# The eight pieces of k's and of v's projection, two by two in the even slots of an eight-core block kernel

## The chip, the cores and the metric

The program runs on the eight cores of one Trainium2 chip, with one launch. Each core computes 128 of the 1024 output rows and recomputes whatever of the earlier rows it needs, so the cores do the same work on shifted windows and exchange nothing. The metric is the device time of the slowest core in microseconds (us). Before the change three runs took 1152.73, 1153.26 and 1154.66 us, median 1153.26 us.

## What is computed

One residual block on x of 1024 x 1024 in f32: a token mixing with two branches, a cross-attention into 256 memory tokens, and a SwiGLU feed-forward. The change lies in the token mixing. Cut to what matters there:

```python
h = rms_norm(x, g_pre_mix[l]);  proj = h @ w_in[l]
# branch a, RWKV-7, 16 heads of 64
z = p + (token_shift(p) - p) * shift_mix          # gives r, k, v and three small inputs
decay = exp(-exp(w_log));  a = sigmoid(iclr_base + za @ iclr_up)
kk = k * key_norm_scale, normalised per head;  k = k * (1 + (a - 1) * key_iclr_scale)
S_t = S_{t-1} diag(w_t) - (S_{t-1} kk_t)(kk_t * a_t)^T + v_t k_t^T ;  y_t = S_t r_t
# branch b, attention over the own chunk of 64 and the 8 before it, 16 heads of 64
s = q k^T * scale + rel_bias ;  out = softmax(s) v
```

## The kernel before

**Tiling.** The 1024 channels are taken in eight pairs of heads (128 channels each). An outer loop of ten iterations, numbered 0 to 9, works on several pairs at once: iteration i projects the inputs of pair i, runs the chunked recurrence (the scan) and the attention of pair i - 1, and carries the state of pair i - 2 through its chunks, one short step after the other. Iterations 1 to 7 hold all of this; in iteration 1 the state's steps are still missing.

**The projections.** Each pair has six weight blocks: k, v, ak, r, aq, av (ak, aq and av are the attention's). Precision is kept by splitting: a weight block is copied by ScalarE into a rounded high half (L816, function `split`), GpSimd subtracts it from the raw block to get the low half (L475), and each of the eight 128-row contraction steps is then three matmuls (L554, L555, L556). k and v are computed for the whole window of 1024 columns, two banks of 512, so one contraction step is six matmuls of 512 columns. Such a step is called a piece: k0 to k7, v0 to v7. ak and av are cut in four pieces of two steps, r and aq in two.

**The slots.** Each iteration has 28 slots (0 to 27). Tables of (slot, name) say what stands in a slot; `steps_at` builds from them, for one iteration, the list by slot, and all five engine programs walk through the same lists, each doing its own part of a step. Within a slot the order on TensorE is: the scan's stage of that slot (L706 for stage A in slot 0, L717 for stage B in slot 1), then the state's step `seq` (L672), then transposes and attention steps, then the projection's pieces from `OF_NEXT`. The short steps around the pieces are, with their slots:

- `seq1` 1, `seq2` 2, `seq3` 4, `seq4` 7, `seq5` 9, `seq6` 12, `seq7` 15: each multiplies the state in bank 0, and VectorE's L1075 must have read the result before the next step may use the bank or the state.
- `TV0` 2, `TV1` 4, `TB0` 7, `TB1` 9, `TQ0` 13, `TQ1` 15: four transposes each into bank 1 (L663), copied out by ScalarE (L913).
- `up0` 3, `up1` 5: decay and rate of the pair, banks 0 and 1 (L611), taken out by ScalarE through Sigmoid (L842, L843).
- `avT` 6 (L623), `sc0` 8 and `sc1` 14 (scores of one head each, L630 and L631), `pT0` 10 and `pT1` 16 (transposes of the probabilities, L635), `out0` 12 and `out1` 18 (L642), `bon` 11 (L619), `own` 12 (L651), `kk` 13 (L616).

All these short steps share banks 0 and 1. k goes to banks 2 and 3, v to 4 and 5. So between two short steps that write the same bank lies a round trip over ScalarE or VectorE, and the pieces are what TensorE does meanwhile.

**The other engines.** What ScalarE does for a projection, it does at the last piece: scale both banks of k or v (L857), then split the next weight block but one (L816). VectorE's part is in tables of its own and in the same slots: `shift k` in slot 8, `shift v` in slot 16 (L1025, L1026), and the steps of a triangular inverse, spread over the slots by `LEVELS_AT` (pairs of L1128 and L1130). The softmax goes sc0 (TensorE), L1053 (VectorE, slot 8), L902 (ScalarE, slot 8), L1110 (VectorE, slot 9), L945 (ScalarE, slot 9), pT0 (TensorE, slot 10); the second head takes slots 14, 15 and 16. GpSimd also adds the mask to the attention's bias (L481) when its DMA, issued by ScalarE at L809, has landed.

Every engine works through its own program in order. Each step waits for semaphores `filled` and `emptied`, one pair for each bank, whose values are counted out from the tables by `count_products`.

After the ten iterations a tail does the gates, the output projection, the cross-attention and the feed-forward. It uses none of these tables.

Of the kernel before, what the change touches and what calls it, by code (L numbers as in the profile page):

```python
# [103 lines left out]
OF_LAST = [(6, "avT"), (8, "sc0"), (10, "pT0"), (11, "bon"), (12, "out0"), (14, "sc1"), (16, "pT1"), (18, "out1")]  # L104
OF_UP = [(3, "up0"), (5, "up1")]
OF_UP_FIRST = [(8, "l0"), (13, "up0"), (15, "up1")]
OF_NEXT = [(n, f"k{n}") for n in range(8)] + [(13, "kk")] + [(8 + n, f"v{n}") for n in range(8)]
OF_NEXT += [(16 + n, f"ak{n}") for n in range(4)] + [(20, "r0"), (21, "r1"), (22, "aq0"), (23, "aq1")]
OF_NEXT += [(24 + n, f"av{n}") for n in range(4)]
OF_GATE = [(24, "l1"), (25, "l2")]  # L110
# [30 lines left out]
def steps_at(i):  # L141
# [10 lines left out]
    if i < PAIRS:  # L152
        found += [(slot, name, i) for slot, name in OF_NEXT]
    by_slot = {}
# [1623 lines left out]
```

## Time and profile before

| | |
|---|---|
| three runs, median | 1153.26 us |
| the profiled execution, device time | 1154.68 us |
| its span on core 0, the slowest | 1152.6 us |
| spans of the eight cores | 1137.2 to 1152.6 us |
| TensorE busy, share of the span | 923.1 us, 80% |
| VectorE, ScalarE, GpSimd busy | 559.7, 529.9, 292.6 us |
| iteration 4, from its stage A to that of iteration 5 | 388.59 to 481.11 us |

The profile is of one execution. A timeline row gives the start in us from the span's beginning, the duration in us, engine, line, operation, what is written from what, the shape and the count; a bracket at its end says how long the engine had been idle before it and what released it. TensorE's matmuls are pipelined, so their recorded durations overlap: six of a piece start 0.23 us apart and last 0.39 us each. The ends of matmuls are modelled. The granted clock is 1.00 for TensorE's higher level (2.4 GHz) and 0.50 for its lower one (1.2 GHz).

### The profile page before, as it was taken

What the parts mean: (1) busy time and instruction counts of PE and PEld (TensorE: products, weight loads), DVE (VectorE), ACT (ScalarE), POOL (GpSimd) and SP (SyncE); (2) the same over time, 40 slices, a digit from 0 to 9 for tenths busy, and PEclk for the clock granted to TensorE, in tenths of its full rate; (3) what the DMA queues carried; (4) which work ended last, traced back from release to release, by engine and by line L of the source; (5) the groups of instructions that cost most, each with busy time, mean ns of one, the idle gap of its engine ahead of it and who ended that gap; (6) DMA issues with size and microseconds to landing.
All of it is one profiled execution on the core that took longest, in us unless ns stands there. A gap on an engine that the chain in (4) does not pass through costs nothing. (4 is left out here: it accounts for less than half of the span.)

```text
span 1152.6 us, 21052 instructions; the slowest of 8 cores (1137.2 to 1152.6 us)
## 1 busy us (share of the span) xinstructions
PE 923.1 (80%) x8766; PEld 746.6 (65%) x8766; DVE 559.7 (49%) x1105; ACT 529.9 (46%) x804; POOL 292.6 (25%) x140
## 2 busy tenths in 40 slices
PE   3795879978988978988978998867875676569977
PEld 2665659658757757856856966846763464349965
DVE  3220651652553464364184265254234876428876
ACT  6253553544345345254354354434323465328765
POOL 0217117117016214413512611702500500000000
PEclk9897999999989989989999998977987988669989
DMA  6312212101211211310211210221307988038993
GB/s 207 107 36 65 75 43 70 55 32 65 64 40 48 79 33 41 97 33 30 83 58 30 66 31 31 65 74 32 92 2 217 321 257 308 17 100 267 324 328 141
DMA packets 37933, 117.09 MB, mean 102 GB/s; under 512 B 4144, under 2 KB 5184, under 8 KB 37712
## 3 DMA queue, kind: packets, MB, share of 16 engines
q1 hardware_dynamic: 31360, 101.07, 27.4%
q10 hardware_dynamic: 6480, 14.69, 4.4%
q8 instruction: 70, 1.15, 0.5%
q14 instruction: 23, 0.19, 0.1%
HBM read 115.17 MB, written 5.82 MB: 105 GB/s over the span
## 5 line engine op out<-in xcount | busy, mean ns | idle before, releaser
L554 PE MATMUL banks<-act_hi,w_hi 128*128 128x512 f32 (+2 forms) x736 | 278.2, 378 | 28.4 <-POOL w_lo L475 13.1
L475 POOL TENSOR_TENSOR w_lo<-w_raw,w_hi 128x1024 fp32r<-128x1024 f32 x57 | 136.0, 2387 | 470.7 <-ACT w_hi L816 470.7
L555 PE MATMUL banks<-act_lo,w_hi 128*128 128x512 f32 (+2 forms) x736 | 253.5, 344 | 0.0
L556 PE MATMUL banks<-act_hi,w_lo 128*128 128x512 f32 (+2 forms) x736 | 253.0, 344 | 0.0
L554 PEld LDWEIGHTS banks<-act_hi,w_hi 128*128 128x128 f32 x736 | 147.2, 200 | 60.3 <-issue 30.7
L1531 DVE TENSOR_TENSOR tail_w_low<-tail_w_ring,tail_w_high 128x1024 fp32r<-128x1024 f32 (+1 forms) x130 | 144.9, 1132 | 52.9 <-ACT tail_w_high L1426 47.9
L1426 ACT ACTIVATE tail_w_high<-tail_w_ring 128x1024 fp32r<-128x1024 f32 (+1 forms) x130 | 120.0, 928 | 76.2 <-PE banks L1317 33.2
L556 PEld LDWEIGHTS banks<-act_hi,w_lo 128*128 128x128 f32 x736 | 146.1, 198 | 12.6
L555 PEld LDWEIGHTS banks<-act_lo,w_hi 128*128 128x128 f32 x736 | 147.7, 201 | 9.4 <-issue 2.1
L1315 PE MATMUL banks<-tail_w_high,tail_act_high 128*128 128x352 f32 (+1 forms) x216 | 83.7, 388 | 25.0 <-DVE tail_w_low L1531 22.8
L1128 DVE TENSOR_TENSOR lane_products<-a_lanes,inverse_lanes 128x126 f32<-128x126 f32 (+22 forms) x248 | 83.5, 337 | 6.7
L1075 DVE SCALAR_TENSOR_TENSOR state<-banks,chunk_decay,chunk_add 128x64 f32<-128x64 f32 x112 | 31.4, 280 | 111.5 <-PE banks L672 111.5
L1316 PE MATMUL banks<-tail_w_high,tail_act_low 128*128 128x352 f32 (+1 forms) x216 | 80.2, 371 | 0.0
L1317 PE MATMUL banks<-tail_w_low,tail_act_high 128*128 128x352 f32 (+1 forms) x216 | 79.7, 369 | 0.0
L1130 DVE TENSOR_TENSOR inverse_lanes<-inverse_lanes,lane_products 128x126 f32<-128x126 f32 (+22 forms) x248 | 65.0, 262 | 8.5
L1315 PEld LDWEIGHTS banks<-tail_w_high,tail_act_high 128*128 128x128 f32 x216 | 43.6, 202 | 37.7 <-DVE tail_w_low L1531 20.9
L816 ACT ACTIVATE w_hi<-w_raw 128x1024 fp32r<-128x1024 f32 x57 | 60.1, 1055 | 0.0
L672 PE MATMUL banks<-state,chunk_map 64*64 64x64 f32 x416 | 36.4, 253 | 18.6 <-DVE state L1075 7.0
L672 PEld LDWEIGHTS banks<-state,chunk_map 64*64 64x64 f32 x416 | 21.9, 140 | 41.3 <-DVE state L1075 12.2
L635 PE MATMUL banks<-consts,probs 128*128 128x128 f32 x80 | 15.8, 343 | 40.6 <-ACT bt_tok L913 34.8
L888 ACT ACTIVATE probs<-banks 128x320 f32<-128x320 f32 x16 | 6.1, 435 | 91.4 <-PE banks L556 91.4
L1317 PEld LDWEIGHTS banks<-tail_w_low,tail_act_high 128*128 128x128 f32 x216 | 43.6, 202 | 4.5
(263 smaller groups left out, 1469.5 us busy)
## 6 DMA issues: line engine op xcount, KB each, us to landing
tail_w_ring<-in_units SPq DMA_DIRECT2D x70, 512.0 KB, 11.2
w_raw<-in_wblocks SPq DMA_DIRECT2D x59, 512.0 KB, 3.7
tail_w_ring<-in_ffn_units SPq DMA_DIRECT2D x64, 352.0 KB, 7.8
bias_scratch<-ext_scratch SPq DMA_DIRECT2D x8, 640.0 KB
bias<-bias_scratch ACTq DMA_DIRECT2D x16, 320.0 KB, 3.0
x_tok<-in_x_win SPq DMA_DIRECT2D x8, 512.0 KB, 12.0
tail_gain_rows<-in_g_rows ACTq DMA_DIRECT2D x7, 512.0 KB, 14.9
inverse_lanes<-in_inv_start ACTq DMA_DIRECT2D x8, 256.0 KB, 2.7
```

The lines of the kernel that those rows point to most:

```text
L475: tt(wlo[:, b % SPLITS], raw[:, b % RAWS], whi[:, b % SPLITS].bitcast(F32), ALU.subtract).then_inc(w_lo, 1)
L554: mm(bank[to][:, 0:width], whi[:, s, kt], e.hi[:, kt, cols], start=kt == 0, stop=False)
L555: mm(bank[to][:, 0:width], whi[:, s, kt], e.lo[:, kt, cols], start=False, stop=False)
L556: last = mm(bank[to][:, 0:width], wlo[:, s, kt], e.hi[:, kt, cols], start=False, stop=kt == KT - 1)
L816: go(whi[:, b % SPLITS], raw[:, b % RAWS], ACT.Copy).then_inc(w_hi, 1)
L1128: tt(W, each(A_lane[:, s, s + 1:], pairs), row, ALU.mult).then_inc(inv, 1)
L1130: tt(T_lane[:, s + 1:, 0:pairs], T_lane[:, s + 1:, 0:pairs], W, ALU.subtract).then_inc(inv, 1)
L1315: mm(to, hi, w_high, start=kt == first, stop=False)
L1316: mm(to, lo, w_high, start=False, stop=False)
L1317: last = mm(to, hi, w_low, start=False, stop=kt == last_kt)
L1426: go(whi[:, k % SPLIT_RING, 0:width_of(u)], ring[:, u % RING, 0:width_of(u)], ACT.Copy).then_inc(w_hi, 1)
L1531: tt(wlo[:, k % SPLIT_RING, part], ring[:, u % RING, part], whi[:, k % SPLIT_RING, part].bitcast(F32), ALU.subtract).then_inc(w_lo, 1)
```

## The change

One line of the tables. Piece n of k stood in slot n and stands in slot 2 (n // 2): k0 and k1 in slot 0, k2 and k3 in slot 2, and so on to k6 and k7 in slot 6. Piece n of v stood in slot 8 + n and stands in slot 8 + 2 (n // 2), so that v7 is in slot 14. The odd slots 1 to 15 keep their short steps and have no piece.

```diff
-OF_NEXT = [(n, f"k{n}") for n in range(8)] + [(13, "kk")] + [(8 + n, f"v{n}") for n in range(8)]
+OF_NEXT = [(2 * (n // 2), f"k{n}") for n in range(8)] + [(13, "kk")] + [(8 + 2 * (n // 2), f"v{n}") for n in range(8)]
 OF_NEXT += [(16 + n, f"ak{n}") for n in range(4)] + [(20, "r0"), (21, "r1"), (22, "aq0"), (23, "aq1")]
```

TensorE, slots 12 to 14 of iteration 1, before: a piece's six rows are L554, L555, L556 twice; L663 is TQ0, L616 is kk, L630 and L631 are sc1.

```order
L663 MATMUL banks<-consts,kq 128x128 x4
L616 MATMUL banks<-kk_cm,consts 128x512 x2
L554 MATMUL banks<-act_hi,w_hi 128x512
L555 MATMUL banks<-act_lo,w_hi 128x512
L556 MATMUL banks<-act_hi,w_lo 128x512
L554 MATMUL banks<-act_hi,w_hi 128x512
L555 MATMUL banks<-act_lo,w_hi 128x512
L556 MATMUL banks<-act_hi,w_lo 128x512
L630 MATMUL banks<-att_k,att_q 128x512
L631 MATMUL banks<-att_k,att_q 128x128
```

And now, from v5 in slot 12:

```order
L554 MATMUL banks<-act_hi,w_hi 128x512
L555 MATMUL banks<-act_lo,w_hi 128x512
L556 MATMUL banks<-act_hi,w_lo 128x512
L554 MATMUL banks<-act_hi,w_hi 128x512
L555 MATMUL banks<-act_lo,w_hi 128x512
L556 MATMUL banks<-act_hi,w_lo 128x512
L663 MATMUL banks<-consts,kq 128x128 x4
L616 MATMUL banks<-kk_cm,consts 128x512 x2
L630 MATMUL banks<-att_k,att_q 128x512
L631 MATMUL banks<-att_k,att_q 128x128
```

v5 stood between kk and sc1; it now stands ahead of TQ0, and sc1 follows kk directly.

ScalarE, slots 6 to 8 of iteration 1, before: L898 ends the copies of avT, L913 is TB0's copy, L857 scales k, L816 splits the weight block ak, L902 is the exponential of sc0.

```order
L898 ACTIVATE att_v_tok<-banks 128x128
L913 ACTIVATE bt_tok<-banks 128x512
L857 ACTIVATE k_cm<-banks,one_minus 128x512 x2
L816 ACTIVATE w_hi<-w_raw 128x1024
L902 ACT_TABLE_LOAD
L902 ACTIVATE probs,att_small<-probs,att_small 128x640
```

And now:

```order
L898 ACTIVATE att_v_tok<-banks 128x128
L857 ACTIVATE k_cm<-banks,one_minus 128x512 x2
L816 ACTIVATE w_hi<-w_raw 128x1024
L913 ACTIVATE bt_tok<-banks 128x512
L902 ACT_TABLE_LOAD
L902 ACTIVATE probs,att_small<-probs,att_small 128x640
```

k7 is in slot 6, and with it its scaling and the split; TB0's copy of slot 7 comes behind them.

ScalarE, slots 14 to 16 of iteration 1, before: L902 is the exponential of sc1, L945 the scaling of the probabilities, L913 TQ1's copy, L857 scales v, L816 splits r, L897 begins the copies of pT1.

```order
L902 ACTIVATE probs,att_small<-probs,att_small 128x640
L809 DMA bias<-bias_scratch 128x640
L945 ACTIVATE probs<-probs,att_small 128x640
L913 ACTIVATE kq_tok<-banks 128x512
L857 ACTIVATE h_own<-banks,one_minus 128x512 x2
L816 ACTIVATE w_hi<-w_raw 128x1024
L897 ACTIVATE probs_T<-banks 128x512
```

And now:

```order
L902 ACTIVATE probs,att_small<-probs,att_small 128x640
L809 DMA bias<-bias_scratch 128x640
L857 ACTIVATE h_own<-banks,one_minus 128x512 x2
L816 ACTIVATE w_hi<-w_raw 128x1024
L945 ACTIVATE probs<-probs,att_small 128x640
L913 ACTIVATE kq_tok<-banks 128x512
L897 ACTIVATE probs_T<-banks 128x512
```

The scaling of v and the split stand ahead of L945 and of TQ1's copy and no longer behind them. VectorE's program is in the same order as before.

## Rows read from the trace of the kernel before

**Rows 1.** Span and mean granted TensorE clock, of the slowest core.

```profile
core 0: 1152.6 us, clock 0.909
```

**Rows 2.** TensorE's waits: line waited for; us in total, times, longest.

```profile
PE banks L635 <- ACT bt_tok L913: 34.8, 7, 5.6
...
PE banks L554 <- POOL w_lo L475: 13.1, 2, 11.0
```

**Rows 3.** Timeline of TensorE, slots 1 to 6 of iteration 4.

```profile
391.26 1.16 PE L717 MATMUL banks<-kt,kq 64*64 64x64 f32 x64
...
392.47 0.50 PE L554 MATMUL banks<-act_hi,w_hi 128*128 128x512 f32 x1
...
394.06 0.33 PE L672 MATMUL banks<-state,chunk_map 64*64 64x64 f32 x4
...
396.30 1.13 PE L611 MATMUL banks<-mem_k,lora_up 64*128 64x512 f32 x4
...
399.60 0.33 PE L672 MATMUL banks<-state,chunk_map 64*64 64x64 f32 x4 [0.59 <-ACT decay L842]
...
402.14 1.13 PE L611 MATMUL banks<-mem_k,lora_up 64*128 64x512 f32 x4
...
404.79 0.74 PE L623 MATMUL banks<-consts,probs 128*128 128x128 f32 x5
```

**Rows 4.** Timeline of VectorE in iteration 4.

```profile
392.50 1.23 DVE L1145 TENSOR_TENSOR b_lower<-banks,consts 128x1024 f32<-128x1024 f32 x1 [6.29 <-PE banks L717]
...
411.60 2.46 DVE L1128 TENSOR_TENSOR lane_products<-a_lanes,inverse_lanes 128x128 f32<-128x128 f32 x1
...
416.13 1.51 DVE L1130 TENSOR_TENSOR inverse_lanes<-inverse_lanes,lane_products 128x135 f32<-128x135 f32 x1
...
417.68 0.29 DVE L1128 TENSOR_TENSOR lane_products<-a_lanes,inverse_lanes 128x126 f32<-128x126 f32 x1
```

**Rows 5.** Timeline of ScalarE in iteration 4.

```profile
404.01 0.68 ACT L843 ACTIVATE mem_v<-banks,par 128x512 f32<-128x512 f32 x1
...
409.25 1.26 ACT L857 ACTIVATE k_cm<-banks,one_minus 128x512 f32<-128x512 f32 x2 [0.83 <-PE banks L556]
...
410.40 1.06 ACT L816 ACTIVATE w_hi<-w_raw 128x1024 fp32r<-128x1024 f32 x1
...
437.86 0.83 ACT L945 ACTIVATE probs<-probs,att_small 128x640 f32<-128x640 f32 x1 [0.93 <-DVE att_small L1110]
...
446.58 0.58 ACT L913 ACTIVATE kt_tok<-banks 128x512 f32<-128x512 f32 x1
```

**Rows 6.** Timeline of TensorE, slots 8 to 18 of iteration 4.

```profile
409.09 1.12 PE L630 MATMUL banks<-att_k,att_q 64*128 64x512 f32 x2
...
419.81 1.30 PE L635 MATMUL banks<-consts,probs 128*128 128x128 f32 x5 [5.55 <-ACT bt_tok L913]
...
425.83 1.31 PE L642 MATMUL banks<-probs_T,att_v_tok 128*64 128x128 f32 x10
...
429.90 1.96 PE L616 MATMUL banks<-kk_cm,consts 128*128 128x512 f32 x4 [0.73 <-issue]
...
433.35 1.09 PE L630 MATMUL banks<-att_k,att_q 64*128 64x512 f32 x2
...
439.27 0.74 PE L635 MATMUL banks<-consts,probs 128*128 128x128 f32 x5 [0.78 <-ACT kq_tok L913]
...
447.21 2.08 PE L642 MATMUL banks<-probs_T,att_v_tok 128*64 128x128 f32 x10 [2.46 <-ACT kt_tok L913]
```

**Rows 7.** Timeline of GpSimd in iteration 4.

```profile
411.54 2.38 POOL L475 TENSOR_TENSOR w_lo<-w_raw,w_hi 128x1024 fp32r<-128x1024 f32 x1 [18.60 <-ACT w_hi L816]
...
415.81 1.68 POOL L481 TENSOR_TENSOR bias<-bias,att_mask 128x640 f32<-128x640 f32 x1 [1.89 <-DMA bias<-bias_scratch]
```

**Rows 8.** Two stretches of 1 us; the number before the DMA share is TensorE's granted clock.

```profile
417.00:418.00 1.00, 0.00 (x0) 0.00 (x0) 0.94 (x2) 0.00 (x0) 0.49 (x1) 0.50 0.01 4
...
448.00:449.00 1.00, 1.00 (x7) 0.89 (x5) 0.19 (x1) 0.00 (x0) 0.67 (x1) 0.50 0.00 0
```

## The prediction

> **What bounds the kernel now.** I read the span and clock of the cores first [rows 1]: core 0 sets the time, and the sum below is made on its span of 1152.6 us, in an execution of 1154.7 us. That is 1.4 us above the median of the three runs, 1153.3 us. The page gives TensorE 80% busy, the next engine 49%. So in the ten iterations TensorE's program sets the pace, and a change counts as far as it adds to or takes from TensorE's idle time or its time at the lower clock. Then came the list of TensorE's waits [rows 2]: the largest in the iterations is pT0 (L635) on ScalarE's copy of TB1, seven times, 34.8 us in all, so 5.0 us in each of iterations 1 to 7. Last came the timelines of one iteration, the fourth [rows 3 to 7]. The reader is to see there how the pieces lie in the round trips. From up0 to seq3, 3.30 us pass (396.30 to 399.60), and seq3 has still waited 0.59 us for ScalarE, with k3 in between. From kk to sc1, 3.45 us pass (429.90 to 433.35), and v5 fills what kk leaves of them.
>
> **What the change moves.** The same instructions run on every engine. A piece lasts about 1.45 us: k1 starts at 392.47 and the next step at 394.06, 1.59 us with the hand-over [rows 3]. Moving a piece ahead of a short step costs its length where the piece filled a round trip, and gains as much where TensorE waited in the gap that it goes to. The eight places in order, for an iteration from 2 to 7:
>
> 1. *k1, seq1 to seq2.* seq2 needs the state from VectorE, which does L1145 first (1.23 us, behind stage B) [rows 4]. Stage B starts at 391.26, seq2 at 394.06 [rows 3]. With k1 ahead of stage B the same chain starts 1.45 us later and k1 covers nothing: +1.4 us. Iteration 1 has no seq steps and pays nothing here.
> 2. *k3, up0 to seq3.* The 3.30 us are ScalarE's and stay. k3 no longer fills 1.45 of them: +1.4 us.
> 3. *k5, up1 to avT.* avT starts 2.65 us after up1 (402.14 to 404.79) and needs both banks; L843, the second of ScalarE's two sigmoids, starts at 404.01 and lasts 0.68 [rows 3, 5]. avT waits for that: +1.4 us.
> 4. *k7, TB0 to sc0.* Here two things meet. k7 no longer covers TB0's copy, and on ScalarE this copy now stands behind k's scaling and the split. From k7's end, about 0.1 us before sc0's start at 409.09 [rows 6], to the scaling 0.25 us, the two scalings 1.15 (409.25 to 410.40), the split 1.0 (1.06 in its row), TB0's copy 0.6 (as the copy in 446.58) [rows 5]: with a hand-over of 0.1, sc0 starts 3.1 us after k7. It was 0.1 us, but seq4 and TB0 (0.7 us) stood ahead of k7. So +2.3 us.
> 5. *v1, sc0 to pT0.* Both pieces between the two steps stay between them, so the cover is the same. The chain was 10.72 us (409.09 to 419.81), 5.55 of it waiting [rows 6], and it passes through VectorE's queue. There L1128 took 2.46 us at 411.60 and L1130 took 1.51 at 416.13 [rows 4]; the next one, of nearly the same size, took 0.29 at 417.68. The first ended with GpSimd's subtraction (411.54, 2.38 us), the second with GpSimd's bias (415.81, 1.68 us) [rows 7]. The subtraction now follows a split that comes before sc0, so it is over when the softmax reaches that queue. That would take 2.2 us off. The bias stays tied to sc0 by its DMA. I expect about 9.2 us where the bias still catches one of the steps ahead of L1110, and 7.8 where it comes too late. This iteration has 5.55 us of wait against a mean of 5.0, so I take 1.3 us off, with 0.6 and 2.9 as ends.
> 6. *v3, pT0 to out0.* 6.02 us (419.81 to 425.83) [rows 6], with TensorE at the lower clock at first: 0.50 at 417 us [rows 8]. A shorter wait leaves less of it, and v3 now covers the pT copies: −0.4 us, between 0 and −1.6.
> 7. *v5, kk to sc1.* The 3.45 us are two passes of f32 and VectorE's L1047 behind them. v5 leaves: +1.4 us. It hides nothing where it goes, as kk waits for TQ0's copy in either order (the 0.73 us idle before it [rows 6]).
> 8. *v7, sc1 to pT1 to out1.* The two pieces stay between sc1 and pT1, but ScalarE scales v and splits r before it scales the probabilities. From sc1: 1.3 us for itself (1.09 in its first row), 2.9 for two pieces, 0.25, 1.15 for the scalings (as from 409.25 to 410.40), 1.0 for the split, 0.75 for L945 (0.83 in its row), 0.5 for TQ1's copy, 0.1: 7.9 us. It was 5.92 (433.35 to 439.27) [rows 5, 6], of which 0.78 was a wait: +2.0 us, and a wait of nearly 3 us ahead of pT1. Behind pT1 ScalarE is 1.1 us sooner at the copies, because the scalings and the split no longer stand there. So the logarithm and root, and TK0's copy at 446.58, are sooner by as much, and out1's wait of 2.46 us shrinks to 1.4: −1.1 us.
>
> The granted clock comes on top. Behind the idle 2.46 us ahead of out1 it was 0.50 at 448 us [rows 8], and out1's ten matmuls took 2.08 us against 1.31 in out0 [rows 6]. The ak piece behind them suffered too. I put this at 1.6 us, and it goes with a wait of 1.4: −1.6 us. Waits of 0.59, 0.73 and 0.78 us had no such effect. The new waits are about 1.5 (place 1), 2.0 and 0.25 (2), 1.5 (3), 2.3 (4), 1.5 (7) and 3 us (8). Those of 2 us and more (places 2, 4, 8 and the one left at 5) may lower the clock in some iterations. Behind place 4 and place 8 a later wait absorbs part of it, so I take +1.0 us in all, between 0 and 4.
>
> Sum for an iteration from 2 to 7: 1.4 + 1.4 + 1.4 + 2.3 − 1.3 − 0.4 + 1.4 + 2.0 − 1.1 − 1.6 + 1.0 = 6.5 us, six times 39. Iteration 1 without place 1: 5.1. In iteration 0 the pieces of v come ahead of up1 on ScalarE too, so the sigmoids that start the chain to GpSimd's products are about 1.4 us later; TensorE waits at its end for a low half, one of the two waits of 13.1 us in all [rows 2]: +1.4. Iterations 8 and 9 and the tail have no such pieces. Together +45 us: 1154.7 + 45 = 1199.7 on the profiled execution, 1198 on the median.
>
> **A rule weighed, at place 5.** In the rows both slowed VectorE instructions read two tensors from SBUF, and both ended when GpSimd's instruction did. The Trainium skill, GPSIMD Engine Reference, section "8. Key points", says that GpSimd shares its SBUF interfaces with VectorE, with contention for instructions that have two SBUF inputs or run in a 2-port mode. By that rule the scalings and shifts, which read a bank, run on beside the moved subtraction, and the full 2.9 us come off; by the row of 416.13 the bias catches the queue again and 1.3 come off. Seven iterations times 1.6 us is 11 us between the two.
>
> **Rivals.**
>
> *A, the releases outweigh the covers: faster.* VectorE's queue freed of the subtraction, and ScalarE freed behind pT1, would remove pT0's 5.0 us, out1's 2.5, and 1.6 + 1.3 of lower clock behind them: 10.4 us an iteration. Against it stand the sure costs 4 × 1.4 + 2.3 + 2.0 = 9.9. It would give −0.5 × 7 = −4 us, 1150 us. It decides where both waits go below about 0.2 us. The bias, still tied to sc0, and TK0's copy, which leaves 1.4 us of out1's wait by place 8, speak against it. 3%.
>
> *B, no change.* The short steps would have to be released earlier than I read, so that only k7's and v7's places cost (4.3 us) and places 5, 6 and 8 give back 4.4. Seq3's wait with k3 in place speaks against it. 1153 us, 2%.
>
> *C, no new lower clock and the full gain at place 5.* 6.5 − 1.0 − 1.6 − 0.6 = 3.3 us an iteration, +24 us, 1177 us. For it: no wait under 1 us lowered the clock. Against it: 2.46 us did. 18%.
>
> *D, the clock falls at most of the new waits.* Three more periods of about 1.6 us, not absorbed, so 3.8 us more an iteration: +27 us, 1225 us. For it: four of the new waits are 2 us long or more, and 2.46 us lowered the clock. Against it: behind places 4 and 8 TensorE waits anyway. The Trainium skill, TensorE: Matmul & The Clock Gate, section "Loop structure matters more than you think", says that the loop nest decides whether matmuls stay warm and asks for them back to back; here each odd slot breaks the row, which is this rival's side. 17%.
>
> The forecast holds 60%. That the change doesn't do what it says is excluded by the order shown above.
>
> **The numbers.** 1198 us, the likeliest case. The range 1176 to 1222 takes in C and most of D. About 0.2% (2.3 us) is what a measurement of this kernel can tell from no change: faster 3% (A), within it 2% (B), slower 95%.
>
> **What would show it.** In the profile after: an idle time of about 1.5 us before seq2 behind L1075, of about 2 us before seq3 behind L842, of 1.5 us before avT behind L843, of over 2 us before L630 behind L913 of bt_tok and of 1.5 us behind L1047. L635 should wait about 3 to 4.5 us for bt_tok and about 3 us for kq_tok. L1128 should take 0.3 us behind L1053, and L642 should wait near 1.4 us. The distance from one stage A to the next should be near 99 us, not 92.5. The prediction is wrong if the steps of banks 0 and 1 don't wait in odd slots, if pT0's wait vanishes, or if the granted clock moves by more than the terms above.

## The result: slower, and the profile after

The changed kernel took 1204.75 us (median of four runs, 1200.14 to 1209.85), the kernel before 1153.44 us. The ratio is 1.0371, with a 95% interval of 1.0313 to 1.0429. The ratios here, and the traces, leave out runs in which one die (four cores) was longer at a lower clock than the other, or which lay 1.5% above the fastest of their kernel; of the changed kernel they keep 1192.53 and 1200.14 us, with a mean of 1196.3, while the medians take in the others. The forecast was 1198 us, range 1176 to 1222.

The view of spans and clocks answers to [rows 1]:

```profile
core 0: 1170.3 us, clock 0.922
...
core 3: 1198.4 us, clock 0.902
...
core 5: 1152.7 us, clock 0.931
...
core 7: 1191.8 us, clock 0.903
```

Before, the eight spans lay between 1137.2 and 1152.6 us. Now they lie between 1152.7 and 1198.4, although the cores do the same work. Core 5 needs what core 0 needed before; core 3 needs 46 us more. A longer span goes with a lower mean clock.

TensorE's waits on core 3 (us in total, times, longest) answer to [rows 2]:

```profile
PE banks L635 <- ACT kq_tok L913: 19.6, 7, 3.2
...
PE banks L635 <- ACT bt_tok L913: 19.3, 6, 3.7
...
PE banks L672 <- DVE state L1075: 15.5, 22, 1.4
...
PE banks L630 <- issue: 15.4, 8, 2.4
...
PE banks L554 <- POOL w_lo L475: 13.7, 2, 12.1
...
PE banks L672 <- ACT decay L842: 13.0, 6, 2.2
...
PE banks L623 <- ACT decay L842: 10.6, 7, 1.5
...
PE banks L630 <- DVE kk_cm L1047: 10.5, 7, 1.5
...
PE banks L642 <- ACT kt_tok L913: 8.4, 5, 2.2
```

The same list of the kernel before had for these lines:

```profile
PE banks L642 <- ACT kt_tok L913: 17.5, 7, 2.8
...
PE banks L672 <- DVE state L1075: 7.0, 16, 1.4
...
PE banks L635 <- ACT kq_tok L913: 5.2, 7, 0.8
...
PE banks L672 <- ACT decay L842: 3.5, 6, 0.6
```

The wait for bt_tok has fallen from 34.8 us to 19.3, and out1's for kt_tok from 17.5 to 8.4. In their place the waits of pT1 for kq_tok, of seq2 for VectorE's state and of seq3 for ScalarE's sigmoid (L842) have grown, and three are new: avT behind the sigmoids, sc0 (L630 behind "issue") and sc1 behind L1047.

The next view is TensorE's timeline of iteration 4 on core 5, where the clock did little (a bracket gives the idle time ahead of the row and what ended it). It answers to [rows 3, 6]:

```profile
402.13 0.33 PE L672 MATMUL banks<-state,chunk_map 64*64 64x64 f32 x4 [1.42 <-DVE state L1075]
...
409.05 0.48 PE L672 MATMUL banks<-state,chunk_map 64*64 64x64 f32 x4 [2.17 <-ACT decay L842]
...
416.89 0.74 PE L623 MATMUL banks<-consts,probs 128*128 128x128 f32 x5 [1.52 <-ACT decay L842]
...
423.27 1.09 PE L630 MATMUL banks<-att_k,att_q 64*128 64x512 f32 x2 [2.03 <-issue]
...
430.84 0.74 PE L635 MATMUL banks<-consts,probs 128*128 128x128 f32 x5 [2.45 <-ACT bt_tok L913]
...
434.93 1.30 PE L642 MATMUL banks<-probs_T,att_v_tok 128*64 128x128 f32 x10
...
443.80 1.09 PE L630 MATMUL banks<-att_k,att_q 64*128 64x512 f32 x2 [1.50 <-DVE kk_cm L1047]
...
451.68 0.74 PE L635 MATMUL banks<-consts,probs 128*128 128x128 f32 x5 [2.75 <-ACT kq_tok L913]
...
458.58 1.31 PE L642 MATMUL banks<-probs_T,att_v_tok 128*64 128x128 f32 x10 [1.53 <-ACT kt_tok L913]
```

The wait of 2.03 us ahead of sc0 has only "issue" as its releaser, but ScalarE's copy of TB0, which stands behind the split, ends at 423.17, and sc0 starts at 423.27:

```profile
422.58 0.59 ACT L913 ACTIVATE bt_tok<-banks 128x512 f32<-128x512 f32 x1
```

In order the steps of TensorE above are seq2, seq3, avT, sc0, pT0, out0, sc1, pT1 and out1. In iteration 4, against core 0 before, sc0 to pT0 takes 7.57 us (10.72 before), pT0 to out0 4.09 (6.02), kk to sc1 still 3.45, sc1 to pT1 7.88 (5.92), pT1 to out1 6.90 (7.94). VectorE in the same iteration answers to [rows 4]:

```profile
425.75 0.28 DVE L1128 TENSOR_TENSOR lane_products<-a_lanes,inverse_lanes 128x128 f32<-128x128 f32 x1
...
429.23 0.16 DVE L1110 RECIPROCAL att_small<-att_small 128x1 f32<-128x1 f32 x1
...
429.68 1.55 DVE L1130 TENSOR_TENSOR inverse_lanes<-inverse_lanes,lane_products 128x130 f32<-128x130 f32 x1
```

and GpSimd to [rows 7]:

```profile
422.76 2.35 POOL L475 TENSOR_TENSOR w_lo<-w_raw,w_hi 128x1024 fp32r<-128x1024 f32 x1 [23.04 <-ACT w_hi L816]
...
429.54 1.54 POOL L481 TENSOR_TENSOR bias<-bias,att_mask 128x640 f32<-128x640 f32 x1 [4.43 <-DMA bias<-bias_scratch]
```

L1128 behind the reduction takes 0.28 us and no longer 2.46, since the subtraction had begun at 422.76, before sc0. The bias (L481) starts at 429.54, 0.3 us after L1110, and catches the step behind it (1.55 us), which nobody waits for.

Core 3 in iteration 5 is another picture. TensorE:

```profile
536.91 2.04 PE L630 MATMUL banks<-att_k,att_q 64*128 64x512 f32 x2 [2.03 <-issue]
...
548.78 1.30 PE L635 MATMUL banks<-consts,probs 128*128 128x128 f32 x5 [3.71 <-ACT bt_tok L913]
```

its clock in between (the number ahead of the DMA share):

```profile
538.00:539.00 1.00, 1.00 (x4) 0.48 (x2) 0.00 (x0) 0.00 (x0) 0.75 (x1) 0.50 0.00 0
```

and VectorE:

```profile
544.53 0.28 DVE L1075 SCALAR_TENSOR_TENSOR state<-banks,chunk_decay,chunk_add 128x64 f32<-128x64 f32 x1 [2.06 <-PE banks L672]
...
544.73 1.55 DVE L1128 TENSOR_TENSOR lane_products<-a_lanes,inverse_lanes 128x135 f32<-128x135 f32 x1
...
547.18 0.15 DVE L1110 RECIPROCAL att_small<-att_small 128x1 f32<-128x1 f32 x1
```

GpSimd's bias:

```profile
544.59 1.53 POOL L481 TENSOR_TENSOR bias<-bias,att_mask 128x640 f32<-128x640 f32 x1 [5.85 <-DMA bias<-bias_scratch]
```

Here the clock is 0.50 behind the wait of 2.03 us. sc0's matmuls take 2.04 us and not 1.09, v0 and v1 are slow, seq5 comes late, and so does its state step on VectorE (544.53). The two steps behind it now meet the bias, one takes 1.55 us, L1110 comes at 547.18, and pT0 starts 11.87 us after sc0.

**Where the time went.** The table gives mean distances in us over all eight cores and iterations 2 to 7, from the starts of stage A (L706), sc0 and sc1 (L630), pT0 and pT1 (L635), out0 and out1 (L642). The two columns "filled" are experiments described below, in which the clock stays up, so their difference is what the waits alone cost.

| | before | before, filled | after, filled | after |
|---|---|---|---|---|
| A to sc0 | 20.50 | 20.51 | 26.60 | 27.90 |
| sc0 to pT0 | 10.19 | 10.19 | 7.57 | 8.52 |
| pT0 to out0 | 6.07 | 5.30 | 4.10 | 4.63 |
| out0 to sc1 | 7.52 | 7.53 | 8.88 | 8.88 |
| sc1 to pT1 | 5.93 | 5.93 | 7.87 | 7.90 |
| pT1 to out1 | 7.94 | 7.94 | 6.90 | 7.04 |
| out1 to the next A | 33.87 | 32.33 | 32.33 | 32.52 |
| an iteration | 92.02 | 89.74 | 94.25 | 97.38 |

Waits: +4.5 us an iteration. The clock: 2.3 us before, 3.1 after on the mean, and on core 3, whose iterations 2 to 7 average 100.5 us, 6.3. On cores 0, 5 and 6, with 95.3 to 95.4 us, it is 1.1: less than before the change. From the first stage A to the last, core 0 took 639.4 us before (117.8 to 757.2) and core 3 takes 695.7 now (115.6 to 811.3): +56.3. What follows the last stage A took 395.3 us and takes 387.0 (−8.3), and the start is 2.2 shorter. Together these are the 45.8 us between the two spans.

### The profile page after: what moved, and what is told of

It is laid out like the page before. It is cut to its first block and busy times, and to the rows that moved or that the text cites. A ratio compares the mean times of both kernels' runs of the same rounds, so it can differ in the third digit from the quotient of the medians.

```text
span 1198.4 us, 21052 instructions; the slowest of 8 cores (1152.7 to 1198.4 us)
## 1 busy us (share of the span) xinstructions
PE 929.4 (78%) x8766; PEld 758.6 (63%) x8766; DVE 567.4 (47%) x1105; ACT 529.2 (44%) x804; POOL 292.3 (24%) x140
## 5 line engine op out<-in xcount | busy, mean ns | idle before, releaser
L554 PE MATMUL banks<-act_hi,w_hi 128*128 128x512 f32 (+2 forms) x736 | 275.6, 374 | 29.2 <-POOL w_lo L475 13.7
L555 PE MATMUL banks<-act_lo,w_hi 128*128 128x512 f32 (+2 forms) x736 | 259.1, 352 | 0.0
L556 PE MATMUL banks<-act_hi,w_lo 128*128 128x512 f32 (+2 forms) x736 | 258.4, 351 | 0.0
L554 PEld LDWEIGHTS banks<-act_hi,w_hi 128*128 128x128 f32 x736 | 150.8, 205 | 51.4 <-issue 18.8
L556 PEld LDWEIGHTS banks<-act_hi,w_lo 128*128 128x128 f32 x736 | 149.6, 203 | 13.7
L555 PEld LDWEIGHTS banks<-act_lo,w_hi 128*128 128x128 f32 x736 | 150.7, 205 | 11.2 <-issue 0.2
L1128 DVE TENSOR_TENSOR lane_products<-a_lanes,inverse_lanes 128x126 f32<-128x126 f32 (+22 forms) x248 | 82.5, 332 | 6.7
L1130 DVE TENSOR_TENSOR inverse_lanes<-inverse_lanes,lane_products 128x126 f32<-128x126 f32 (+22 forms) x248 | 67.5, 272 | 8.5
L672 PE MATMUL banks<-state,chunk_map 64*64 64x64 f32 x416 | 36.7, 255 | 34.8 <-DVE state L1075 15.5
L816 ACT ACTIVATE w_hi<-w_raw 128x1024 fp32r<-128x1024 f32 x57 | 60.1, 1054 | 0.0
L635 PE MATMUL banks<-consts,probs 128*128 128x128 f32 x80 | 15.2, 333 | 40.2 <-ACT kq_tok L913 19.6
L1316 PEld LDWEIGHTS banks<-tail_w_high,tail_act_low 128*128 128x128 f32 x216 | 43.4, 201 | 3.5
## 6 DMA issues: line engine op xcount, KB each, us to landing
x_tok<-in_x_win SPq DMA_DIRECT2D x8, 512.0 KB, 12.1
```

The costliest lines, as they stand in the source:

```text
L554: mm(bank[to][:, 0:width], whi[:, s, kt], e.hi[:, kt, cols], start=kt == 0, stop=False)
L555: mm(bank[to][:, 0:width], whi[:, s, kt], e.lo[:, kt, cols], start=False, stop=False)
L556: last = mm(bank[to][:, 0:width], wlo[:, s, kt], e.hi[:, kt, cols], start=False, stop=kt == KT - 1)
L816: go(whi[:, b % SPLITS], raw[:, b % RAWS], ACT.Copy).then_inc(w_hi, 1)
L1128: tt(W, each(A_lane[:, s, s + 1:], pairs), row, ALU.mult).then_inc(inv, 1)
L1130: tt(T_lane[:, s + 1:, 0:pairs], T_lane[:, s + 1:, 0:pairs], W, ALU.subtract).then_inc(inv, 1)
```

## The experiments

The first four undo parts of the change or do one part alone.

**k's half alone.**

```diff
-OF_NEXT = [(n, f"k{n}") for n in range(8)] + ...
+OF_NEXT = [(2 * (n // 2), f"k{n}") for n in range(8)] + ...
```

> Only k's pieces stand two by two; v's stay one in each slot. Theory (the change's places add up, each with its own wait, and the lower clock comes on top): places 1 to 6 as in the changed kernel. In a core without new dips of the granted clock: waits of 1.4, 2.2, 1.5 and 2.0 us before seq2, seq3, avT and sc0, the distance from sc0 to pT0 near 7.6 us and from pT0 to out0 near 4.1, so about +1.5 to +2.6 us an iteration; with dips in some cores 1170 to 1190 us. Rival (the new waits before sc1 and pT1, so v's half, carry the loss): under 1160 us.

Measured: 1184.8 us, ratio 1.0247 (1.0211 to 1.0284). On the mean sc0 to pT0 took 8.0 us, pT0 to out0 5.3, an iteration 96.2. The theory's range held for the time. Its +1.5 to +2.6 us an iteration was for a core without new falls of the clock, and there was none: the cores average 95.9 to 96.5 us, and pT0 to out0 took 5.3 us where 4.1 was expected. The distances of v's half are those of before (5.93 and 7.94).

**v's half alone.**

```diff
-... + [(8 + n, f"v{n}") for n in range(8)]
+... + [(8 + 2 * (n // 2), f"v{n}") for n in range(8)]
```

> Only v's pieces stand two by two; k's stay one in each slot. Theory (places add up): +1.4 us before sc1, +2.0 before pT1, -1.1 and -1.6 us at out1, +1.4 us once in iteration 0: 1158 to 1172 us, the wait before pT0 unchanged at about 5.0 us. Rival (v's half carries the loss): over 1180 us.

Measured: 1164.18 us, ratio 1.0071 (1.0047 to 1.0095). Two of its waits:

```profile
PE banks L635 <- ACT bt_tok L913: 35.1, 7, 5.4
...
PE banks L635 <- ACT kq_tok L913: 19.7, 7, 3.2
```

35.1 us for bt_tok, as before the change, so the shorter wait before pT0 belongs to k's half. 19.7 us for kq_tok are the wait before pT1. The two halves give 1.0247 and 1.0071, in sum 1.032; the whole gives 1.037, with an interval that reaches down to 1.031. So the halves add up, as far as this can be told.

**TensorE in pairs, the other engines as before.** `steps_at` gives TensorE the paired table and the other four programs the old one.

```diff
-        found += [(slot, name, i) for slot, name in OF_NEXT]
+        early = lambda slot, name: slot - slot % 2 if paired and product_of(name)[0] in ("k", "v") else slot
+        found += [(early(slot, name), name, i) for slot, name in OF_NEXT]
```

> TensorE's program as in the changed kernel, the programs of ScalarE, GpSimd and VectorE as in the kernel before: the copies of TB0 and TQ1 stand ahead of the scalings and the splits again. Theory (lost cover costs at four places 1.4 us, and the early split gives back at pT0 what it costs before sc0): the wait before sc0 falls from 2.0 to about 0.7 us, pT1 comes 5.9 us after sc1 and out1 7.9 us after pT1, but sc0 to pT0 takes about 10 us again, because GpSimd's subtraction stands in VectorE's way: about 1200 us, hardly other than the changed kernel. Rival (ScalarE's new order is the cause of most of the loss): 1175 us or less.

Measured: 1212.17 us, ratio 1.0489 (1.0448 to 1.053). ScalarE's new order, and GpSimd's with it, was on the whole no cause of the loss: without it the kernel is slower still, and slower than the 1200 us expected. What the order costs ahead of sc0 and pT1 it more than gives back ahead of pT0 and out1. TensorE's timeline on core 0, iteration 4 (lines are one higher in this file: L631 is sc0, L636 is pT1):

```profile
440.81 1.09 PE L631 MATMUL banks<-att_k,att_q 64*128 64x512 f32 x2 [0.73 <-issue]
...
473.26 0.74 PE L636 MATMUL banks<-consts,probs 128*128 128x128 f32 x5 [2.17 <-ACT kq_tok L914]
```

sc0 waits 0.73 us, as the theory had it, and sc0 to pT0 takes 9.95 us on the mean again, with 34.7 us of waits for bt_tok. But sc1 to pT1 takes 7.3 us in most iterations (7.4 on the mean) and not the 5.9 expected, with ScalarE in its old order. VectorE shows why (L1076 is seq7's state step, L1111 the reciprocal of the softmax):

```profile
470.55 0.28 DVE L1076 SCALAR_TENSOR_TENSOR state<-banks,chunk_decay,chunk_add 128x64 f32<-128x64 f32 x1 [2.02 <-PE banks L673]
...
471.66 0.15 DVE L1111 RECIPROCAL att_small<-att_small 128x1 f32<-128x1 f32 x1
```

seq7 stands behind v6 and v7 on TensorE now. Its state step stands ahead of the inverse's steps and of the reciprocal in VectorE's program, and the softmax waits for it.

In the changed kernel this second path is there too, but hidden. On core 5 in iteration 4 the reciprocal of the second head (L1110) starts at 449.50 and takes 0.16 us, and ScalarE can't use it yet:

```profile
449.32 1.05 ACT L816 ACTIVATE w_hi<-w_raw 128x1024 fp32r<-128x1024 f32 x1
450.27 0.82 ACT L945 ACTIVATE probs<-probs,att_small 128x640 f32<-128x640 f32 x1
```

In all 48 iterations counted ScalarE goes from the split to L945 without idle time, about 0.6 us after the reciprocal is there. So in the changed kernel ScalarE's scaling and split set the 7.9 us; taken away, they give back about 0.5 us, because the path over seq7 then sets 7.3 to 7.4.

**The kernel before with one split moved.** From iteration 1, ak's split stands in slot 10 on ScalarE and GpSimd; each of the two programs gets the same lines.

```diff
+LATE_SPLIT_AT = 10
...
-                    if last and product in BLOCK_NAMES:
+                    if last and product in BLOCK_NAMES and not (product == "k" and i):
                         split(block_of(product, of) + SPLITS)
+                if slot == LATE_SPLIT_AT and 1 <= i < PAIRS:
+                    split(block_of("k", i) + SPLITS)
```

> The kernel before, with one thing moved: from iteration 1 the split of ak's weight block (ScalarE's copy and GpSimd's subtraction) stands in slot 10 and not in slot 7, behind the softmax of the first head. Theory (GpSimd's subtraction holds VectorE's L1128 for 2.2 us in the chain from sc0 to pT0): that distance falls from 10.1 to 7.6 to 8.8 us, the lower clock behind it is shorter, 1130 to 1145 us. Rival (the chain is VectorE's and ScalarE's own work and the shorter chain in the changed kernel has another cause, such as k's scaling being done earlier): the distance stays over 9.5 us, 1150 to 1155 us.

Measured: 1132.91 us, ratio 0.9805 (0.9764 to 0.9845). sc0 to pT0 took 7.34 us, in all 48 iterations counted, a little less than the 7.6 to 8.8 expected. In iteration 4 on core 0 (L638 is pT0)

```profile
405.15 1.30 PE L638 MATMUL banks<-consts,probs 128*128 128x128 f32 x5 [2.17 <-ACT bt_tok L916]
```

and GpSimd's subtraction comes when pT0 is over:

```profile
409.06 2.38 POOL L476 TENSOR_TENSOR w_lo<-w_raw,w_hi 128x1024 fp32r<-128x1024 f32 x1 [27.40 <-ACT w_hi L819]
```

The bias starts only at 411.40 here, behind the subtraction, so both of GpSimd's instructions are out of the softmax's way. In iteration 4 of the kernel before they had held VectorE for 2.2 us (L1128, 2.46 against 0.28) and 1.2 us (L1130, 1.51 against 0.30), and 10.72 − 7.34 is 3.4. ScalarE's own part of the split had not been in that chain: it was over at 411.46, and the exponential started 0.30 us later, behind VectorE. So GpSimd's place beside the softmax was the 2.6 us that the change gave back, and it can be had without pairs.

**The clock.** Extra matmuls on constant data keep TensorE at work where it would wait. They write a bank that nobody reads at that time. `FILL_AT` gives slot and number, here first for the changed kernel and then for the kernel before.

```diff
+FILL_AT = {3: 6, 5: 4, 7: 6, 9: 8, 13: 4, 15: 9, 17: 4}
+FILL_AT = {9: 18, 17: 7}
...
+                if 1 <= i < PAIRS and slot in FILL_AT:
+                    if slot < 16:
+                        pe.wait_ge(b_made, i)
+                    else:
+                        taken_out(pe, "own", i)
+                    for _ in range(FILL_AT[slot]):
+                        mm(bank[6 if slot < 16 else 2], e.hi[:, 0, 0:P], e.hi[:, 0, 0:HALF], start=True, stop=True)
```

> The changed kernel, and in iterations 1 to 7, ahead of the places where TensorE waits, extra matmuls of 512 columns on constant data into a bank that nobody reads: 6 in slot 3, 4 in 5, 6 in 7, 8 in 9, 4 in 13, 9 in 15, 4 in 17. Each is 0.23 us, so they fill the new waits to within 1 us and add no time to them. Theory (the waits themselves cost 3 us an iteration, the rest of the loss is TensorE's lower clock behind them, which differs from core to core): the granted clock stays at 1.00 in the iterations, the distance between two stages A falls to 93.5 to 95 us on all cores, the spans of the cores lie within 12 us of each other, the time is 1150 to 1170 us. Rival (the cores differ for another reason, such as their DMAs, or the waits alone carry the loss): 1195 us or more.

Measured: 1168.1 and 1170.0 us are the two runs to go by (the two others took 1241.6 and 1246.4), so there is no interval. The expectation of at most 1170 us is met at its edge; that the waits cost 3 us an iteration was too little, they cost 4.5. TensorE's clock over iterations 2 to 7, in the changed kernel on cores 3 and 5:

```profile
205.00:811.00 606.00, 502.93 (x5643) 407.99 (x5642) 272.57 (x649) 242.01 (x396) 188.67 (x90) 0.93 0.15 48
...
205.00:777.00 572.00, 470.88 (x5623) 382.82 (x5623) 271.94 (x648) 241.74 (x396) 189.00 (x90) 0.99 0.16 50
```

and in the filled one:

```profile
205.00:765.00 560.00, 517.26 (x5787) 414.52 (x5786) 270.70 (x647) 241.76 (x396) 189.47 (x90) 1.00 0.16 51
```

The clock is 1.00 on every core, every one of the 48 iterations takes between 94.18 and 94.30 us, and the spans of the cores lie within 8.7 us (1157.6 to 1166.3). Before the filling the iterations took 94.2 to 103.5 us. So the spread between cores is the lower clock behind the new waits and what it sets off.

Which waits these are can be counted in the trace of the changed kernel, over eight cores and iterations 2 to 7. In all there are 85 stretches at 0.50, and each began in one of TensorE's waits or shortly behind it: 44 of them at seq3 (48 waits of 2.17 us), 14 at sc0 (2.03 us), 13 at pT0 (2.45 to 3.78 us), 7 at pT1 (2.75 us), 6 at out1 (up to 1.54 us), 1 at sc1 (1.50 us), and none at seq2 (1.42 us) or avT (1.52 us). On cores 0, 5 and 6 seq3's are the only ones.

> The kernel before with such extra matmuls, 18 in slot 9 (ahead of pT0's wait of 5 us) and 7 in slot 17 (ahead of out1's wait of 2.5 us). Theory (the lower clock behind these two waits costs about 1.3 and 1.6 us an iteration): 1130 to 1142 us. Rival (the clock's share is hidden by other waits): 1150 to 1156 us.

Measured: 1138.26 us, ratio 0.9886 (0.9815 to 0.9957), an iteration 89.74 us. The two waits kept their length in the table, pT0 to out0 fell by 0.8 us and what follows out1 by 1.5. 1.3 and 1.6 were expected; the first is smaller, because at the full clock `bon` behind pT0 waits 0.8 us for ScalarE's copy (L620 behind L906 in this file).

**Both splits late.** r's split moves from slot 15 to slot 17 in the same way.

> The kernel before with ak's split in slot 10, as in the earlier run of 1132.9 us, and r's split behind slot 17's copies and not in slot 15. Theory (place 8's release: pT's copies, logarithm and root come 1.05 us sooner when the split does not stand ahead of them, the wait before out1 falls from 2.5 to about 1.5 us and the clock stays up behind it): 1112 to 1122 us. Rival (the chain from pT1 to out1 is not ScalarE's): 1131 to 1134 us.

Measured: 1119.31 us, ratio 0.9691 (0.9671 to 0.971). pT1 to out1 took 6.99 us against 7.94, out1's wait 1.63 us against 2.45, and a stretch at 0.50 followed it 2 times of 48, where it had followed 46 times with ak's split alone moved.

> The same with 6 extra matmuls in slot 9, ahead of the 2.4 us of wait that are left before pT0. Theory: no lower clock in iterations 1 to 7, pT0 to out0 4.1 to 4.6 us, 1103 to 1115 us. Rival (2.4 us of idle time no longer lower the clock once the rest is gone): no difference to the run without them.

Measured: 1113.09 us, ratio 0.9638 (0.9623 to 0.9653), the fastest of all, 42 us below the kernel before in the same series (1154.73) and 79 us below the fastest run of the changed kernel. pT0 to out0 took 5.30 us, as in the kernel before with the filling, and not the 4.1 to 4.6 expected. On four cores the clock still fell for a moment in one to three iterations.

**Pairs in the odd slots.**

```diff
+OF_NEXT = [(2 * (n // 2) + 1, f"k{n}") for n in range(8)] + [(13, "kk")] + [(9 + 2 * (n // 2), f"v{n}") for n in range(8)]
```

> The pieces two by two in the odd slots (k0 and k1 in slot 1, v6 and v7 in slot 15) and the even slots without a piece. k7 and v7 stand where they stood, so ScalarE's order is that of the kernel before. Theory (a short step behind another on the same bank waits for the round trip that no piece covers; counted from the rows of the kernel before): waits of about 0.9 us before up0, 1.0 before up1, 1.0 before seq4, 1.2 before seq5, 2.3 before bon, 0.4 before TQ0, 1.2 before seq7, none before seq2, seq3, avT, sc0 and sc1; sc0 to pT0 stays near 10 us, pT0 to out0 rises to 6.6; in all +3.9 us an iteration ahead of what the clock does, 1172 to 1190 us. Rival (what costs is the pairing itself, wherever the pairs stand): 1200 to 1210 us. Second rival (what costs is only the three round trips over Sigmoid and L1047, which are covered here): 1155 us or less.

Measured: 1185.0 us, ratio 1.0252 (1.0233 to 1.0271), an iteration 96.3 us on the mean. Its waits on core 6:

```profile
PE banks L635 <- ACT bt_tok L913: 25.1, 7, 4.6
...
PE banks L672 <- DVE att_small L1053: 15.7, 14, 1.1
...
PE banks L619 <- ACT probs_T L898: 11.8, 7, 1.9
...
PE banks L672 <- ACT att_v_tok L897: 7.9, 7, 3.1
...
PE banks L611 <- DVE state L1075: 5.4, 6, 0.9
```

seq5 and seq7 wait 1.1 us behind the reduction (L1053), bon (L619) up to 1.9, up1 (L611 behind the state) 0.9, and seq4 behind att_v_tok about 0.8, as one of its seven waits is 3.1. The count had 1.2, 1.2, 2.3, 1.0 and 1.0. So the count of round trips and covers, made on the rows of the kernel before, also holds for an order that had not been run. pT0 to out0 took 8.8 us on the mean where 6.6 were counted. In iteration 4 of core 0 the first piece behind bon ran at the lower clock, its matmuls 0.43 us apart and not 0.23, which the count had left aside. How much of the 2.2 us this makes was not separated.

## Why the prediction was right, and where it was not

**Places 1, 2, 3, 4 and 7: right.** The mechanism is as read, and waits of 1.42, 2.17, 1.52, 2.03 and 1.50 us stand where the prediction put 1.5, 2.0, 1.5, 2.3 and 1.5. From stage A to sc0 it counted 1.4 + 1.4 + 1.4 + 2.3 = 6.5 us; the filled pair gives 6.1, as a piece costs 1.36 us there and not 1.4.

**Place 5: right mechanism, wrong size.** It took 1.3 us off; the waits alone give 2.6. Its own rows put 2.2 us on the subtraction by itself, and how 1.3 follows from them is not worked out. L635 was to wait 3 to 4.5 us for bt_tok; it waited 2.45 to 2.85 in 36 of 48 iterations. The bias's DMA, which was to catch the queue again, came 0.3 us too late for it at the full clock and did catch it where the clock had fallen. The Trainium skill, GPSIMD Engine Reference, section "8. Key points", has contention of the two engines for instructions with two SBUF inputs. The trace agrees: the same L1128 took 2.46 us beside the subtraction and 0.28 without it. The full 2.9 us that the prediction worked out beside that rule were nearer than the 1.3 it chose. Of the 1.6 us that it weighed between the two, 1.3 came.

**Place 6: too small.** It took 0.4 us off, with 1.6 as the end. Waits gave 1.2 back (5.30 to 4.10) and waits and clock together 1.4 on the mean; on core 5 in iteration 4 it was 1.9.

**Place 8: right.** 7.9 us was expected from sc1 to pT1 and 7.88 came, and −1.1 to out1 became −1.04. ScalarE's scaling and split set it, as the prediction has it. What it didn't name is the second path under them: seq7 comes late behind v6 and v7, its state step holds up the reciprocal in VectorE's queue, and without ScalarE's new order this path alone makes 7.3 to 7.4 us. So the 2.0 us can't be had back by ScalarE's order alone.

**The clock: the step that failed.** +1.0 us an iteration with 4 as its end was taken for the new waits, in the belief that later waits absorb the falls at places 4 and 8. Beside the 1.6 us taken off at out1, it was to leave the clock's cost an iteration 0.6 us lower; it rose by 0.8 on the mean of the cores (2.3 to 3.1) and by 4.0 on core 3. The most regular part is place 2, which the prediction named among its waits of 2 us, but where no later wait was said to absorb it: the clock fell in 44 of 48 iterations, and stage A to sc0 takes 27.90 us against 26.60 with the filling. At place 4 the opposite of absorbing happened in the 14 iterations where the clock fell: slow v0 and v1 delay seq5, its state step stands ahead of the reciprocal, the bias catches up, and 7.57 us become up to 11.87. At place 8, the longest of the new waits (2.75 us), it fell in 7 of 48 only. So the length of a wait doesn't by itself say whether the clock falls, and what does is not shown here. The removed share, 1.6 at out1, measured 1.54.

**Iteration 0 and the tail.** The longest wait for a low half went from 11.0 to 12.1 us, a rise of 1.1 where 1.4 was expected; in core 3 the first stage A even came 2.2 us earlier, within the spread of the cores. That the part behind the last stage A takes 8.3 us less was not foreseen.

**The sum.** Waits were counted as 7.1 us an iteration and are 4.5. The clock was counted as −0.6 and is +4.0 on the slowest core (6.3 − 2.3). The total of 6.5 stands against 8.5 on core 3 and 5.4 on the mean. From the first stage A to the last, 44.1 us were forecast and 56.3 came; outside it, +1.4 were forecast and −10.5 came. So the closeness of the time, 1204.75 or 1196.3 us against 1198, is in good part luck: too little taken off at places 5 and 6, too little put on for the clock, and a shorter tail cancelled. What was sound is the list of places and the sign. Of the rivals, C's arithmetic (3.3 us an iteration) gives the time of cores 0, 5 and 6 (95.3 to 95.4 us an iteration), though the clock fell there too, and 0.6 us of that arithmetic has no source in C's text. D's gives 10.3 us; cores 3 and 7, with 8.5 and 8.0, lie between it and the forecast. The slowest core sets the time.

## What to carry to other kernels

Between two short steps on the same bank lies a round trip over another engine, and a filler of 1.4 us is worth its whole length there and nothing where the engine doesn't wait. Count them gap by gap from a timeline, and list for every step that comes later what is queued behind its successors on each engine. When several cores must finish, waits of 2 us and more can cost twice: the clock behind them fell on some cores and not on others, and the slowest core collects the falls. An instruction of GpSimd beside a dependent chain on VectorE is cheaply moved: two splits put behind the softmax gave 3.1%.

## What the runs showed of the hardware that was not expected

TensorE's level fell to 0.50 behind waits of 2.03 and 2.17 us in some iterations and not in others of the same length, and rarely behind one of 2.75 us (14, 44 and 7 times of 48): in iterations 2 to 7 the clock's share was 1.1 us an iteration on cores 0, 5 and 6 and 6.3 on core 3. In the kernel before, the waits of 2.45 us ahead of out1 and of 4.5 us and more ahead of pT0 were followed by 0.50 in all 48 iterations. Busy matmuls in the gap kept it at 1.00 without exception over 48 iterations in two kernels; in the third, which was filled at one wait alone, it still fell now and then.

The kernel whose cores are out of step finished its tail sooner. In ten of the eleven kernels traced here, the before among them, the eight cores reach their last stage A within 4 to 9.2 us of each other, and the part behind it takes 388.7 to 390.2 us on the mean of the cores. In the changed kernel they reach it up to 35 us apart (777.6 to 812.3), and the tail takes 382.4. Its slowest core, with 387.0, gains less than the 8.3 us above say: core 0 before had the longest tail of its execution, 395.3 where the mean was 388.7. A faster landing of the tail's weights does not explain it. The median for a unit of 512 KB, on the slowest core, fell from 11.2 us to 9.4, but it is 9.5 in both filled kernels, whose cores are in step and whose tails take 389.7 and 390.2. The cause was not tried by itself.
